# Twelve weight splits moved from VectorE to GpSimd behind two norms

## The diff under test

In `norm_dve` the six `split_lo` calls for slabs 2 to 7 go, and VectorE instead waits at the end until all eight slabs of the group are counted. GpSimd makes these splits, for `cv` and `up0`, with the same subtraction on the same buffers: for each slab it waits for the high part of this slab and for the count of the low part before it.

```diff
@@ gpsimd program, behind the load of wgrp
+            def split_beside(G):
+                for q in range(2, SLABS):
+                    pool.wait_ge(hi_ready, SLABS * G + q + 1)
+                    pool.wait_ge(lo_ready, SLABS * G + q)
+                    nc.gpsimd.tensor_tensor(wlo[:, q % RING], wraw[:, q % RING], whi[:, q % RING].bitcast(F32), ALU.subtract).then_inc(lo_ready, 1)
+            split_beside(G0["cv"])
+            split_beside(G0["up0"])
@@ norm_dve
-                for what, n in (("x", 0), ("x", 1), ("l", 0), ("x", 2), ("l", 1), ("x", 3), ("l", 2), ("s", 2), ("l", 3), ("x", 4),
-                                ("s", 3), ("x", 5), ("l", 4), ("s", 4), ("x", 6), ("l", 5), ("s", 5), ("l", 6), ("s", 6), ("s", 7)):
+                for what, n in (("x", 0), ("x", 1), ("l", 0), ("x", 2), ("l", 1), ("x", 3), ("l", 2), ("x", 4), ("l", 3), ("x", 5),
+                                ("l", 4), ("x", 6), ("l", 5), ("l", 6)):
                     if what == "x":
                         scale_chunk(*CHUNKS[n])
-                    elif what == "l":
-                        lo_chunk(i, n, src_)
                     else:
-                        split_lo(dve, nxt, n)
+                        lo_chunk(i, n, src_)
+                dve.wait_ge(lo_ready, SLABS * (nxt + 1))
```

More of the change, by code:

```diff
@@ L2381, in norm_dve @@
             def norm_dve(i, nxt, scale_chunk, src_):
-                for what, n in (("x", 0), ("x", 1), ("l", 0), ("x", 2), ("l", 1), ("x", 3), ("l", 2), ("s", 2), ("l", 3), ("x", 4),
-                                ("s", 3), ("x", 5), ("l", 4), ("s", 4), ("x", 6), ("l", 5), ("s", 5), ("l", 6), ("s", 6), ("s", 7)):
+                for what, n in (("x", 0), ("x", 1), ("l", 0), ("x", 2), ("l", 1), ("x", 3), ("l", 2), ("x", 4), ("l", 3), ("x", 5),
+                                ("l", 4), ("x", 6), ("l", 5), ("l", 6)):
                     if what == "x":
                         scale_chunk(*CHUNKS[n])
-                    elif what == "l":
+                    else:
                         lo_chunk(i, n, src_)
-                    else:
-                        split_lo(dve, nxt, n)
+                dve.wait_ge(lo_ready, SLABS * (nxt + 1))
             def over(a_, k0, k1):
```

## What the kernel has to compute

```python
def reference(...):
    x = first_block(...)                 # its last step:
    #   x = _layernorm(DEEPNORM_ALPHA * x + y, ln_g[layer], ln_b[layer])
    return second_block(x, ...)

def second_block(x, meta, ...):
    h = jnp.concatenate([meta_b, x], axis=1)
    u = rms_norm(h, g_pre_mix[l])
    proj = u @ w_in[l]
    ...
    h = h + rms_norm(m @ w_o[l], g_post_mix[l])
    u = rms_norm(h, g_pre_mlp[l])
    f = jnp.square(jax.nn.relu(u @ w_up[l])) @ w_down[l]
    h = h + rms_norm(f, g_post_mlp[l])
```

## Where the time went without the edit

| | before |
|---|---|
| time, median of 3 runs | 2392.66 us (2392.61 to 2392.73) |
| profiled execution | 2391.72 us, span 2389.9 us |
| TensorE (PE) busy, matmuls | 2353.8 us, 98% |
| VectorE (DVE) busy | 1549.1 us, 65% |
| ScalarE (ACT) busy | 1214.2 us, 51% |
| GpSimd (POOL) busy | 17.1 us, 1% |
| weight splits on VectorE, line 378 | 752, 916.1 us in all |
| granted TensorE clock, mean | 0.997 |

### Profiler output for the unedited kernel

One profiled execution on the slowest core, in us unless ns is written; L12 is line 12 of the kernel. 1 busy time (PEld: TensorE's weight loads), 2 busy tenths in 40 slices (PEclk: granted clock), 3 DMA queues, 4 the chain that ended last, 5 costly groups with the idle time before them and its releaser, 6 DMA issues.

```text
span 2389.9 us, 48367 instructions
## 1 busy us (share of the span) xinstructions
PE 2353.8 (98%) x20027; PEld 2199.2 (92%) x20027; DVE 1549.1 (65%) x1911; ACT 1214.2 (51%) x1597; POOL 17.1 (1%) x36
## 2 busy tenths in 40 slices
PE   9999999989999999999999999999999999999998
PEld 9999799879998899999999999999999888888886
DVE  8689588576774455657799876656745444565445
ACT  5686563354564466754653346465544333444343
POOL 0000000000000000000000000000000000000000
PEclk9999999999999999999999999999999999999999
DMA  8465565325556655564566565654666666665654
GB/s 277 133 184 170 183 190 186 98 74 183 179 168 187 189 152 159 178 204 134 160 194 184 164 186 174 185 182 149 196 200 173 192 188 189 185 186 183 194 187 147
DMA packets 216553, 419.88 MB, mean 176 GB/s; under 512 B 17056, under 2 KB 19440, under 8 KB 215648
## 3 DMA queue, kind: packets, MB, share of 16 engines
q1 hardware_dynamic: 207520, 397.98, 54.2%
q0 software_dynamic: 2560, 10.59, 1.4%
q10 hardware_dynamic: 6288, 8.61, 1.3%
HBM read 410.84 MB, written 6.29 MB: 175 GB/s over the span
## 4 chain that ended last, share of the span: by engine, by line
PE 91%; DVE 5%; ACT 2%; issue 1%; DMA 1%; DVEq 0%; ACTq 0%
PE ps L513 26%; PE ps L514 25%; PE ps L515 25%; PE ps L1177 5%; PE ps L1179 3%; DVE wlo L378 1%; PE ps L731 1%; ACT whi L374 1%; PE ps L647 1%; DMA regions<-in_a_a 1%; PE ps L739 0%; PE ps L995 0%; DVE regions L2065 0%; DMA wraw<-in_a_w_in 0%; DVE act_parts L2379 0%
## 5 line engine op out<-in xcount | busy, mean ns | idle before, releaser
L378 DVE TENSOR_TENSOR wlo<-wraw,whi 128x1024 fp32r<-128x1024 f32 x752 | 916.1, 1224 | 754.4 <-ACT whi L374 752.4
L374 ACT ACTIVATE whi<-wraw 128x1024 fp32r<-128x1024 f32 x752 | 793.5, 1060 | 1004.5 <-PE ps L515 901.3
L513 PE MATMUL ps<-act_parts,whi 128*128 128x256 f32 (+3 forms) x3968 | 1128.7, 284 | 9.8 <-DVE act_parts L2379 6.6
L514 PE MATMUL ps<-act_parts,whi 128*128 128x256 f32 (+3 forms) x3968 | 1117.0, 281 | 0.0
L515 PE MATMUL ps<-act_parts,wlo 128*128 128x256 f32 (+3 forms) x3968 | 1115.7, 281 | 0.0
L513 PEld LDWEIGHTS ps<-act_parts,whi 128*128 128x128 f32 x3968 | 746.5, 188 | 17.9 <-issue 12.9
L514 PEld LDWEIGHTS ps<-act_parts,whi 128*128 128x128 f32 x3968 | 748.6, 189 | 0.7
L515 PEld LDWEIGHTS ps<-act_parts,wlo 128*128 128x128 f32 x3968 | 746.6, 188 | 0.0
L515 PE MATMUL ps<-whi,regions_r 128*128 128x512 f32 x512 | 202.2, 395 | 0.0
L513 PE MATMUL ps<-whi,regions_r 128*128 128x512 f32 x512 | 202.2, 395 | 0.0
L514 PE MATMUL ps<-wlo,regions_r 128*128 128x512 f32 x512 | 202.2, 395 | 0.0
(11 more groups left out here) (392 smaller groups left out, 1677.5 us busy)
## 6 DMA issues: line engine op xcount, KB each, us to landing
wraw<-in_a_w_in SPq DMA_DIRECT2D x128, 512.0 KB, 3.8
wraw<-in_w_up SPq DMA_DIRECT2D x128, 512.0 KB, 4.0
wraw<-in_w_down SPq DMA_DIRECT2D x128, 512.0 KB, 4.3
wraw<-in_w_in SPq DMA_DIRECT2D x112, 512.0 KB, 3.8
wraw<-in_b_w_qg SPq DMA_DIRECT2D x64, 512.0 KB, 4.2
wraw<-in_a_w_out SPq DMA_DIRECT2D x32, 512.0 KB, 3.8
wraw<-in_w_k_shared SPq DMA_DIRECT2D x32, 512.0 KB, 3.8
wraw<-in_w_v_shared SPq DMA_DIRECT2D x32, 512.0 KB, 4.2
```

The source lines that it names most:

```text
L374: nc.scalar.activation(whi[:, q % RING], wraw[:, q % RING], ACT.Copy).then_inc(hi_ready, 1)
L378: nc.vector.tensor_tensor(wlo[:, q % RING], wraw[:, q % RING], whi[:, q % RING].bitcast(F32), ALU.subtract).then_inc(lo_ready, 1)
L513: mm(o, hi_s, hi_m, start=first, stop=False, skip_group_check=True)
L514: mm(o, hi_s, lo_m, start=False, stop=False, skip_group_check=True)
```

## A guess before measuring

The prediction took TensorE, busy 98% of the span, to bound the kernel. A gain of 5 us and collisions costing 7 us summed to +2 us on 2392.7 us: 2394.7 us, range 2388.0 to 2399.5.

## On the chip

Run time stayed within half a per cent, up by 0.17%.

| | after |
|---|---|
| time, median of 22 runs | 2396.45 us (2393.37 to 2398.85); before, beside it, 2392.61 us (22 runs) |
| ratio to before | 1.0017, 95% interval 1.0011 to 1.0023: 2.6 to 5.5 us slower, medians 3.8 us apart |
| profiled execution | 2395.6 us, span 2393.8 us |
| VectorE busy | 1545.5 us (before 1549.1), with 740 splits in place of 752 |
| GpSimd busy | 47.0 us (before 17.1) |

Splits worth 14.6 us (12 x 1.22 us) left VectorE, but its busy time fell by 3.6 us only. The two stages moved in opposite ways, each measured between two instructions that every trace has. From the first statistic of the second layer norm on VectorE to the first square-fold behind it the traces show 32.95 us before and 31.22 us after (-1.7 us).

What follows compares the result with a forecast made beforehand.

Steps and rivals of the forecast that it cites:

- The gain: Stages of the second layer norm and post-mix norm: 5 us realistic of 6.6 us that TensorE waits for VectorE's low parts.
- GpSimd's split costs 1.0 to 2.9 us: Twelve subtractions added on GpSimd: each 1.0 to 2.9 us, likely 2, fast enough for TensorE's 2.8 us per slab.
- Two of GpSimd's splits meet the first additions of the second stage: Start of the post-mix norm's stage: VectorE's additions wait for GpSimd's splits of slabs 2 and 3, 3 us lost.
- Later splits reopen 3 us of waits: After the first collisions, GpSimd's later splits hold up VectorE again and bring back 3 us of TensorE's waits.
- 1 us lost in the stage of the layer norm: Stage of the second layer norm: additions wait for GpSimd's splits if two-operand SBUF reads exclude each other, 1 us lost.
- Sum of the collisions: Both stages: 3 us at the second's start, 1 us in the other, 3 us of reopened waits; 7 us lost.

## Looking back

### Why the prediction was right, and where its sizes were off

**The main cause.** The kernel became 3.8 us slower (ratio 1.0017, 1.0011 to 1.0023) because GpSimd's subtractions and VectorE's two-input operations on SBUF shut each other out, and VectorE's operations are what TensorE waits for in the stage behind the post-mix norm. With GpSimd filling the same buffers at the same places in nearly the same time (2.22 instead of 2.36 us for a slab) without reading, the kernel took 2387.27 us, 5.1 us under the kernel before (ratio 0.9980, 0.9971 to 0.9989): GpSimd's reading cost about 9 us, more than the move could give.

**The prediction was 2394.7 us, slower by 2 us, range 2388.0 to 2399.5, with most of the chance on no change beyond 0.2%.** The measured 2396.45 us lies within it, on the forecast side. Point by point:

- *The gain: 5 of the 6.6 us that TensorE waits for VectorE in both stages, the rest being 1.6 us of short waits ahead of VectorE's splits.* Right in size: the kernel gets 5.1 us when GpSimd only writes. The reading behind it was a little off, since the trace before has only 1.2 us of such short waits (0.63, 0.32 and 0.26 us).
- *GpSimd's split costs 1.0 to 2.9 us, likely 2, and keeps pace with TensorE's 2.8 us per slab.* Right in the bound, a little low: 2.34 to 2.41 us alone, and up to 2.88 us where it waited for VectorE. Its being slower than VectorE's 1.22 us was not the trouble: fills that only write took 2.22 us, and TensorE's waits for VectorE in the stage behind the post-mix norm fell to 0.9 us.
- *Two of GpSimd's splits meet the first additions of the second stage while TensorE is idle: 3 us lost.* Right in place and size. The two additions grew from 0.42 us each to 1.69 and 2.12 us, and TensorE's wait for the first low part from 0.6 to 3.6 us.
- *Later splits reopen 3 us of waits.* Right: behind the first wait TensorE still idled for 1.97 and 1.41 us, against 0.32, 1.26 and 1.58 us before. In this stage VectorE's additions and subtractions grew by 7.6 us together (5.5 and 2.2 us, summed from the timelines), and the six splits that left it were worth 7.3 us: nothing was freed.
- *1 us lost in the stage of the layer norm.* Near in size, wrong in the place, so the size is luck. The chunks there scale and shift out of PSUM and were not held up, and their subtractions began in the gaps between GpSimd's splits. What was held up were two products of 128 x 128 from SBUF that build a diagonal matrix, 2.63 us instead of 0.48 us, and they read one tensor from SBUF each; TensorE waited 1.5 us for them. This stage still gained (31.22 us against 32.95 us), since its waits for VectorE fell from 2.8 to 0.5 us.
- *Sum of the collisions 7 us.* This term was too small: the change as made took 9 us more than the same change with GpSimd only writing. By the traces 7.6 us of it lie in the stage behind the post-mix norm (35.03 against 27.45 us, forecast 6) and 1.3 us in the other (31.22 against 29.95 us, forecast 1). One part that the prediction left out is TensorE's clock. Behind the idle 3.6 us it was granted 0.50 of the full speed from 1658 to 1660 us (the 1.2 GHz level; 0.61 on the mean from 1656 to 1660 us), and 1.00 before the idle time and in the same stage of the kernel before. Fifteen steps of 0.213 us instead of 0.117 us from matmul to matmul make 1.4 us; how much of that a later wait would have covered anyway was not tried. Nor is it shown that the idle time alone brought the clock down: in the stage of the layer norm it stood at 0.50 from 1120 to 1124 us in the kernel before too, where the trace has no wait of TensorE above 0.2 us from 1114 to 1121 us, and at 1.00 with the splits behind that norm alone moved, where TensorE had waited 2.0 us.

The Trainium skill ("SBUF — State Buffer", Who interferes with whom) states that a VectorE instruction with two SBUF inputs contends with a GpSimd instruction that reads SBUF and not with one that only writes it. The Trainium skill ("SBUF — State Buffer", Summary: rules for kernel authors) states that of such a pair the second to issue blocks fully. The runs agree: 1.69 to 2.87 us beside a subtraction, 0.42 to 1.23 us beside a memset. The Trainium skill ("SBUF — State Buffer", Who interferes with whom) also states that `tensor_scalar` can enter a two-port mode and then contend with GpSimd. The pair of diagonal products, 2.63 us beside a subtraction and 1.25 us beside a memset, fits that, but no run here shows in which mode they ran.

Which splits matter was tested one stage at a time. With the splits behind the post-mix norm alone moved, the kernel took 2397.77 us (ratio 1.0023, 1.0013 to 1.0033) and the stage 35.05 us instead of 30.79 us. With those behind the layer norm alone moved, the time did not change measurably (ratio 1.0000, 0.9991 to 1.0009). With the additions of the second stage reading PSUM in place of SBUF, its loss fell from 4.2 to 1.2 us; the rest moved to the subtractions of the low parts, of which one took 2.79 us instead of 0.69 us.

**What stays open.** The two stages explain 2.5 us of the 3.8 us (4.2 lost, 1.7 gained). The other 1.4 us are there in the trace before the first stage begins, in code that the change doesn't touch: the stretch from 466 to 524 us took 58.7 us after and 56.9 us before. It took 56.8 to 58.7 us in six traces of kernels that do not differ there, so scatter is the likely reason, and 2.6 us is the lower end of the interval; it was not followed further. The gain of the first stage scatters too: it took 32.95 and 32.37 us in two traces with its splits on VectorE, and 30.74 to 31.97 us in three with them on GpSimd.

### What to carry to other kernels

An idle engine is not a free one: before moving elementwise work from VectorE to GpSimd, list VectorE's instructions that read SBUF twice beside it, and take the whole of GpSimd's duration as the possible delay of each that lies on the path. In these runs VectorE's two-input additions went side by side with work that GpSimd only writes, and with GpSimd's splits when their second operand was in PSUM; a `tensor_scalar` from SBUF to SBUF was held up by both kinds. In the profile such a block shows as a duration, 1.69 us where the same form takes 0.42 us, and not as a wait, so compare the durations of one form before looking for idle time.

### What the runs showed of the hardware beyond that

- In these rows the two engines take turns. GpSimd's first split in the second stage ended at 1653.01 us and its next began at 1653.15 us, and VectorE's held addition got through there (it ended at 1653.29 us) before the next one was held. Where VectorE stood ahead, GpSimd's record grew from 2.36 to 2.88 us.
- A `tensor_scalar` of 128 x 128 with one SBUF tensor was held up even by a memset (1.25 us for two instead of 0.48 us), while two-input additions of 128 x 256 beside the same kind of memset kept their 0.42 us.
- Behind an idle time of 3.6 us TensorE started again and was soon granted 0.50 of its clock (matmuls 0.213 us apart from 1656.96 to 1660.16 us), and so it was with the splits behind the post-mix norm alone moved (0.50 from 1658 to 1660 us, behind 3.6 us). In the kernel before, with waits of up to 1.6 us in this stage, every stretch of it shows 1.00. The stage of the layer norm shows that such a wait is not the only way down: in the kernel before TensorE was granted 0.50 there from 1120 to 1124 us, while it ran products of 128 x 128 and had no such wait ahead of it.
